# First stretch of a two-block model: row norm, pooling and modulation arranged anew

## The edit

The first norm is taken token by token on the untransposed rows, squares summed on ScalarE and rows scaled on VectorE. The means less the token itself become products of these rows with a band matrix on TensorE; ScalarE applies the gain to the outcome, and the shift only enters the first 16 tokens. All twelve parts of the modulation are summed on VectorE, in another order, each column set used as soon as it is there. The second norm's squares are added in pairs on GpSimd and the rest on TensorE. The gain and shift of that norm's lower half come ahead of the first slab, those of its upper half (parts 8 and 9) ahead of the second, and parts 10 and 11 are summed in the MLP. The lines that come new, cut to the core:

```diff
+        seen = (row <= at) & (at < row + w)
+        for first in range(2):
+            count = np.minimum(at + 1, w) if first == 0 else w
+            bands[:, first, g] = np.where(seen, np.float32(1) / np.asarray(count, np.float32), 0) - (row == at)
...
+ADA_ORDER = (2, 0, 3, 1, 4, 5, 6, 8, 7, 9, 10, 11)
+ADA_SLOT = (0, 1, 2, 3, 0, 1, 2, 3, 0, 2, 1, 3)
...
+    def modulation(i):
+        g, slot = ADA_ORDER[i], ADA_SLOT[i]
+        if slot in ADA_SLOT[:i]:
+            before = max(n for n in range(i) if ADA_SLOT[n] == slot)
+            sy.wait_ge(sem("ada_columns"), before + 1)
+        sy.dma_start(m.ada_ring[:, slot], t["ada_w"][0, :, 512 * g:512 * g + 512]
+                     .rearrange("(k p) n -> p k n", p=P)).then_inc(sem(f"ada_in{slot}"), 16)
+    modulation(0)
+    for j in range(4):
+        sy.dma_start(m.x_rows[:, j], t["x"][0, P * j:P * j + P]).then_inc(sem(f"x_in{j}"), 16)
+    for i in range(1, 8):
+        modulation(i)
...
+        if s == 0:
+            modulation(8)
+            modulation(9)
+        elif s == 1:
+            modulation(10)
+            modulation(11)
+        elif s == SLABS["w_out"]:
...
+    def windows(k):
+        g = k // 2
+        if k < 4:
+            te.wait_ge(sem("x_copied"), k + 5)
+        else:
+            te.wait_ge(sem("windows_copied"), k - 3)
+        for j in range(4):
+            if k == 0:
+                te.wait_ge(sem("x_normed"), j + 1)
+            n = P + 16 if j < 3 else P
+            mm = te.matmul(bank[:, k % 4, P * j:P * j + n], m.xn[:, j, P * k:P * k + P], m.bands[:, min(j, 1), g, 0:n],
+                           start=j == 0, stop=j == 3, skip_group_check=True)
+        mm.then_inc(sem("windows_full"), 1)
+    def ada_sums(i):
+        g, slot = ADA_ORDER[i], ADA_SLOT[i]
+        te.wait_ge(sem("ada_step"), 8 * i + 8)
+        if i >= 2:
+            te.wait_ge(sem("mod_made"), i - 1)
         for c in range(4):
+            a = m.ada_ring[:, slot, 0, P * c:P * c + P] if i < 10 else m.ada1_acc[:, 2 * (i % 2) + c // 2, P * (c % 2):P * (c % 2) + P]
+            mm = te.matmul(bank[:, 6 + i % 2, 4 * g + c:4 * g + c + 1], a, ones[:, 0:1], start=True, stop=True)
+        mm.then_inc(sem("ada_columns"), 1)
+    def mix_pool(o):
+        g, n = o // 2, o % 2
+        if o == 0:
+            te.wait_ge(sem("pool_w_in"), 16)
+        if n == 0:
+            te.wait_ge(sem("pooled_scaled"), 2 * g + 2)
+        if o % 4 == 0:
+            te.wait_ge(sem("pooled_made"), o // 4 + 1)
+        if o < 4:
+            te.wait_ge(sem("windows_copied"), o + 5)
+        elif o > 4:
+            te.wait_ge(sem("x_mixed"), o - 4)
+        b = o if o < 4 else (5, 0, 1, 2)[o - 4]
+        for k in range(2):
+            mm = te.matmul(bank[:, b], m.pool_w[:, g, k, P * n:P * n + P], m.pooled[:, 2 * g + k], start=k == 0, stop=k == 1)
+        mm.then_inc(sem("pool_full"), 1)
...
+    ada_sums(0)
+    for k in range(DT):
+        windows(k)
+        if k == 5:
+            ada_sums(1)
...
+    ada_sums(2)
+    for o in range(3):
+        mix_pool(o)
+    ada_sums(3)
     mix_pool(3)
+    ada_sums(4)
+    mix_pool(4)
+    mix_pool(5)
+    ada_sums(5)
+    mix_pool(6)
+    mix_pool(7)
+    te.wait_ge(sem("table_made"), MILESTONE["table_made"])
+    for p in range(4):
+        if p == 2:
+            ada_sums(6)
+        te.wait_ge(sem("squares_paired"), p + 1)
+        for j in range(4):
+            mm = te.matmul(bank[:, 4, j:j + 1], m.pooled[:, 2 * p, P * j:P * j + P], m.mean_ones[:, 0:1], start=p == 0 and j == 0,
+                           stop=p == 3, skip_group_check=True)
+    mm.then_inc(sem("meaned"), 1)
     def mlp(layer, norm, next_norm, u_hi, u_lo, sq, beside=None):
...
+                    def after_k(kk):
+                        if k == 0 and kk == 2:
+                            ada_sums(8)
+                    starting = layer == 0 and half == 0 and g == 0
                     slab(s + k, group, m.h_hi[:, 4 * k:4 * k + 4], m.h_lo[:, 4 * k:4 * k + 4], k == 0, k == 1,
+                         before_k if half == 0 and g == 0 else None, before_n, k_outer=starting,
+                         after_k=after_k if starting else None)
+                    if starting and k == 0:
+                        ada_sums(9)
+                if layer == 0 and half == 0 and g == 2:
+                    ada_sums(10)
+                    ada_sums(11)
...
+    for j in range(4):
+        se.wait_ge(sem(f"x_in{j}"), 16)
+        se.activation(m.xn[:, j], m.x_rows[:, j], ACT.Square, accum_out=m.x_ms[:, j:j + 1]).then_inc(sem("x_summed"), 1)
+    se.wait_ge(sem("x_summed"), 4)
+    se.activation(m.x_ms[:, :], m.x_ms[:, :], ACT.Sqrt, scale=1.0 / D, bias=m.eps[:, 0:1]).then_inc(sem("x_rooted"), 1)
     for k in range(DT):
         se.wait_ge(sem("x_turned"), k + 1)
+        se.activation(m.xT[:, k], bank[:, k % 4], ACT.Copy).then_inc(sem("x_copied"), 1)
+    se.wait_ge(sem("band_summed"), MILESTONE["band_summed"])
+    se.activation(m.band_sums[:, :, :].rearrange("p g t -> p (g t)"), bank[:, 4, 0:64], ACT.Copy).then_inc(sem("band_sums_copied"), 1)
+    for h in range(2):
+        for k in range(4 * h, 4 * h + 4):
+            se.wait_ge(sem("windows_full"), k + 1)
+            se.activation(m.pooled[:, k], bank[:, k % 4], ACT.Copy).then_inc(sem("windows_copied"), 1)
+        if h:
+            se.wait_ge(sem("looked_up"), MILESTONE["looked_up"])
...
+        se.wait_ge(sem(f"mix_gain{h}"), MILESTONE[f"mix_gain{h}"])
+        for k in range(4 * h, 4 * h + 4):
+            se.wait_ge(sem("windows_copied"), k + 1)
+            se.activation(m.pooled[:, k], m.pooled[:, k], ACT.Copy, scale=m.gain[:, k:k + 1]).then_inc(sem("pooled_scaled"), 1)
...
+    def ada(i, ks=range(8)):
+        slot = ADA_SLOT[i]
+        acc = m.ada_ring[:, slot, 0] if i < 10 else m.ada1_acc[:, 2 * (i % 2):2 * (i % 2) + 2].rearrange("p a n -> p (a n)")
+        for k in ks:
+            if k == 0:
+                ve.wait_ge(sem(f"ada_in{slot}"), 16 * ADA_SLOT[:i + 1].count(slot))
+                ins = ve.tensor_scalar(acc, m.ada_ring[:, slot, 0], m.c_act[:, 0:1], None, ALU.mult)
+            else:
+                ve.wait_ge(sem("ada_step"), 8 * i + k)
+                ins = ve.scalar_tensor_tensor(out=acc, in0=m.ada_ring[:, slot, k], scalar=m.c_act[:, k:k + 1], in1=acc,
+                                              op0=ALU.mult, op1=ALU.add)
+            ins.then_inc(sem("ada_step"), 1)
+    def mod(i):
+        a = 4 * ADA_ORDER[i]
+        ve.wait_ge(sem("ada_columns"), i + 1)
+        ve.tensor_tensor(m.mod[:, a:a + 4], bank[:, 6 + i % 2, a:a + 4], m.vec[:, VEC_AT["ada_b"] + a:VEC_AT["ada_b"] + a + 4],
+                         ALU.add).then_inc(sem("mod_made"), 1)
+        ve.wait_ge(sem("mod_made"), i + 1)
+    def gains(at, scale_at, norm_at, n=8):
+        return ve.scalar_tensor_tensor(out=m.gain[:, at:at + n], in0=m.mod[:, scale_at:scale_at + n], scalar=1.0,
+                                       in1=m.vec[:, norm_at:norm_at + n], op0=ALU.add, op1=ALU.mult)
+    def mix_gain(h):
+        gains(4 * h, 8 + 4 * h, VEC_AT["norm_mix_g"] + 4 * h, 4).then_inc(sem(f"mix_gain{h}"), 1)
+    def shifted(h):
+        if h == 0:
+            ve.wait_ge(sem("band_sums_copied"), MILESTONE["band_sums_copied"])
+        part = m.band_shift[:, 4 * h:4 * h + 4]
+        n = own.on(ve.tensor_tensor(part.rearrange("p (g k) t -> p g k t", k=2),
+                                    m.band_sums[:, 2 * h:2 * h + 2].unsqueeze(2).broadcast_to([P, 2, 2, 16]),
+                                    m.mod[:, 4 * h:4 * h + 4].rearrange("p (g k) -> p g k", k=2).unsqueeze(3).broadcast_to([P, 2, 2, 16]),
+                                    ALU.mult))
+        ve.wait_ge(own.sem, n)
+        ve.wait_ge(sem("pooled_scaled"), 4 * h + 4)
+        head = m.pooled[:, 4 * h:4 * h + 4, 0:16]
+        ve.tensor_tensor(head, head, part, ALU.add).then_inc(sem("pooled_made"), 1)
+    def mixed_in(h):
+        a = VEC_AT["pool_scale"] + 4 * h
+        name = f"pool_gain{h}"
+        ve.tensor_tensor(m.gain[:, 32 + 4 * h:36 + 4 * h], m.mod[:, 16 + 4 * h:20 + 4 * h], m.vec[:, a:a + 4], ALU.mult).then_inc(sem(name), 1)
+        ve.wait_ge(sem(name), MILESTONE[name])
+        for o in range(4 * h, 4 * h + 4):
+            ve.wait_ge(sem("pool_full"), o + 1)
+            ve.wait_ge(sem("x_copied"), o + 1)
+            b = o if o < 4 else (5, 0, 1, 2)[o - 4]
+            ve.scalar_tensor_tensor(out=m.xT[:, o], in0=bank[:, b], scalar=m.gain[:, 32 + o:33 + o], in1=m.xT[:, o],
+                                    op0=ALU.mult, op1=ALU.add).then_inc(sem("x_mixed"), 1)
...
+    first_steps, last_steps = range(4), range(4, 8)
+    ve.wait_ge(sem("silu_made"), MILESTONE["silu_made"])
     ada(0)
+    ve.wait_ge(sem("x_rooted"), MILESTONE["x_rooted"])
+    n = own.on(ve.reciprocal(m.x_ms[:, :], m.x_ms[:, :]))
+    ve.wait_ge(own.sem, n)
+    for j in range(4):
```

(185 more changed lines are left out.)

193 lines of the change are left out of this document (20 added, 173 removed).

## The computation

```python
c_act = jax.nn.silu(c)
mod = c_act @ ada_w[0] + ada_b[0]                  # 1024 x 6144
sh1, sc1, g1, sh2, sc2, g2 = jnp.split(mod, 6, axis=-1)
h = rmsnorm(x, norm_mix_g[0]) * (1.0 + sc1) + sh1
# pool_mixer: four groups of 256 columns, windows 2, 4, 8, 16
#   pooled = mean of the last min(t + 1, win) tokens - h
#   y = (pooled @ pool_w[group]) * pool_scale
x = x + g1 * pool_mixer(h, pool_w[0], pool_scale[0])
h = rmsnorm(x, norm_mlp_g[0]) * (1.0 + sc2) + sh2
x = x + g2 * (jnp.square(jax.nn.relu(h @ mlp_w1[0])) @ mlp_w2[0])
```

## Baseline

| | |
|---|---|
| time, median of 3 | 1905.17 us (1902.21 to 1905.22) |
| profiled execution | 1902.54 us, span 1900.9 us |
| busy, whole span | PE 1801.9, DVE 1038.5, ACT 642.2, POOL 92.5 us |
| 0 to 140 us: PE, DVE, ACT, POOL busy | 79.41, 99.63, 29.46, 35.97 us |

### Profiler output for the unedited kernel

How to read it: one execution, slowest core, us unless ns; L and a number is a source line. 1 busy time by engine, 2 the same in 40 slices (tenths; PEclk the granted TensorE clock), 3 DMA queues, 4 the chain that set the end, 5 groups by cost and what they waited for, 6 DMA issues and landing times. The chain is left out here.

```text
span 1900.9 us, 21595 instructions
## 1 busy us (share of the span) xinstructions
PE 1801.9 (95%) x8894; PEld 1464.2 (77%) x8894; DVE 1038.5 (55%) x1334; ACT 642.2 (34%) x813; POOL 92.5 (5%) x99
## 2 busy tenths in 40 slices
PE   5659999999999899999999998999899999999998
PEld 2228888888778778888888786787788888888887
DVE  5875575467744554224346567555656642456634
ACT  2124311332233343123334632334544431244422
POOL 2400010001000000000000011011000000000000
PEclk8669999999899999999999998999999999999999
DMA  9722375246322222323323241002232322322321
GB/s 374 279 77 89 109 244 201 91 141 237 129 89 89 89 89 89 111 89 95 106 89 94 72 111 40 7 2 67 76 113 89 109 91 89 109 91 92 108 89 67
DMA packets 123953, 210.14 MB, mean 111 GB/s; under 512 B 14045, under 2 KB 48501, under 8 KB 123856
## 3 DMA queue, kind: packets, MB, share of 16 engines
q1 hardware_dynamic: 114944, 174.94, 27.9%
q0 software_dynamic: 8240, 31.01, 4.7%
q10 hardware_dynamic: 672, 2.82, 0.4%
HBM read 205.58 MB, written 4.73 MB: 111 GB/s over the span
## 5 line engine op out<-in xcount | busy, mean ns | idle before, releaser
L1708 DVE TENSOR_TENSOR w_lo<-raw,w_hi 128x2048 fp32r<-128x2048 f32 x138 | 316.4, 2292 | 485.2 <-ACT w_hi L1227 485.0
L1227 ACT ACTIVATE w_hi<-raw 128x2048 fp32r<-128x2048 f32 x138 | 263.9, 1913 | 597.1 <-PE bank L546 571.6
L546 PE MATMUL bank<-h_hi,w_hi 128*128 128x512 f32 x736 | 291.7, 396 | 6.0 <-DVE h_lo L1755 5.1
L546 PE MATMUL bank<-h_lo,w_hi 128*128 128x512 f32 x736 | 288.5, 392 | 0.0
L546 PE MATMUL bank<-h_hi,w_lo 128*128 128x512 f32 x736 | 288.1, 391 | 0.0
L546 PE MATMUL bank<-u_hi,w_hi 128*128 128x512 f32 x512 | 200.7, 392 | 0.0
L546 PE MATMUL bank<-u_hi,w_lo 128*128 128x512 f32 x512 | 199.4, 389 | 0.0
L546 PE MATMUL bank<-u_lo,w_hi 128*128 128x512 f32 x512 | 199.2, 389 | 0.0
L546 PE MATMUL bank<-f_hi,w_hi 128*128 128x512 f32 x496 | 193.0, 389 | 0.0
L546 PE MATMUL bank<-f_lo,w_hi 128*128 128x512 f32 x496 | 193.0, 389 | 0.0
L546 PE MATMUL bank<-f_hi,w_lo 128*128 128x512 f32 x496 | 192.9, 389 | 0.0
(11 more groups left out here) (381 smaller groups left out, 2438.5 us busy)
## 6 DMA issues: line engine op xcount, KB each, us to landing
raw<-in_mlp_w SPq DMA_DIRECT2D x128, 512.0 KB, 4.6
raw<-in_w_ffn_up SPq DMA_DIRECT2D x64, 512.0 KB, 4.5
ada_ring<-in_ada_w POOLq DMA_DIRECT2D x24, 1024.0 KB, 5.5
ada_ring<-in_ada_w SPq DMA_DIRECT2D x9, 2048.0 KB, 11.7
raw<-in_w_ffn_down SPq DMA_DIRECT2D x32, 512.0 KB, 4.7
raw<-in_w_in SPq DMA_DIRECT2D x20, 512.0 KB, 4.5
raw<-in_sgu_w_in SPq DMA_DIRECT2D x16, 512.0 KB, 4.8
x_rows<-in_ada_w SPq DMA_DIRECT2D x3, 2048.0 KB, 10.1
```

What stands on the lines that cost most here:

```text
L546: mm = te.matmul(bank[:, n], a, b, start=first and k == 0 and j == 0, stop=last and k == 3 and j == 2, skip_group_check=s == SLABS["ffn"] + 1)
L1227: se.activation(m.ring(s)[0], m.raw[:, slot], ACT.Copy).then_inc(sem("hi_made"), 1)
L1708: ve.tensor_tensor(lo, m.raw[:, slot], hi.bitcast(F32), ALU.subtract).then_inc(sem("lo_made"), 1)
```

## Measured

Change in run time: -1.8%.

The changed kernel takes 1869.45 us (median of 4 runs, 1868.63 to 1870.18), the kernel before 1903.69 us beside it (1900.9 to 1905.22): 34.2 us less, a ratio of 0.9816 with a 95% interval of 0.9804 to 0.9827. The profiled execution after has a span of 1868.1 us and a mean granted clock of 0.974; before, 1900.9 us and 0.967.

The account below looks back on a forecast made before the run. VectorE was taken to bound the stretch ahead of the first MLP: first matmul 48 us sooner, 37 us left after the first group, some 2 us lost later, about 35 us remaining, so 1870 us, between 1856 and 1887.

Parts of the forecast that it names:

- The sum up to the first matmul: VectorE's work ahead of the first MLP matmul, added up from about 18 us: matmul near 89 us, 48 us sooner.
- eight sums: Modulation sums on VectorE ahead of the first MLP matmul: 6.0 us each, making 48 us.
- row scalings: Four row scalings on VectorE ahead of the first MLP matmul: about 3 us.
- eight additions of pool and residual: On VectorE ahead of the first MLP matmul: 0.75 us each, making 6 us.
- all the rest: Ahead of the first matmul: small columns and semaphores 5 us, waits and paired squares 4, diagonal, split and first norm tile 5.
- The 18 us: Start of VectorE's sums: about 18 us, where the vectors are there.
- The second half of the norm: Ahead of the second weight slab: waits for two more sums (12 us), a split and gains; slab starts near 110 us.
- the end of the first group at 124: First MLP group on TensorE: ends near 124 us, where before its 96 matmuls ended near 161 us.
- the forecast 37: Lead over the kernel before at the end of the first MLP group: 37 us.
- The price of the last two sums inside the MLP: Last two modulation sums, now in the first MLP: some 2 us, together with the common end of the four tiles.
- The common end: Common end of the four tiles in the first MLP: some 2 us, together with the last two sums.
- The way to a slower kernel: Pooling chain makes VectorE wait some 5.5 us at each of eight sums, 44 us: 1914 us; chance of slower 0.03.

## Looking back

### Why the forecast total held, though two of its steps missed

**The main cause.** VectorE bounds the stretch up to the first MLP (it is what releases the first MLP matmul in both kernels), and the change takes time off VectorE's way there: that matmul starts at 84.04 us instead of 136.87, and the kernel ends 34.2 us sooner (1869.45 us against 1903.69). The two numbers differ because part of the lead is given back inside the MLP. Two parts of the gain were shown by runs of their own; of a third, runs show the size but not which piece of the change makes it:

- *Some 12.6 us: VectorE no longer shares the stretch with GpSimd's additions of the first norm and the windows.* With all 17 of these additions cut to one column and every instruction of VectorE left at its size, the kernel before took 1892.28 us instead of 1904.88, and the seven steps of a sum fell to the same length everywhere (752 ns each; before, 968 to 981 on the mean). The opposite on the changed kernel: ten GpSimd additions that nobody reads made it 16.2 us longer (1885.65 us). Not all of the slowing is gone: four additions of squares that the change gives to GpSimd still lengthen the steps, to 796 ns on the mean. The Trainium skill, page "SBUF — State Buffer", section "Who interferes with whom", says that a VectorE instruction with two inputs in SBUF contends with a GpSimd instruction that reads SBUF, over a shared pair of ports that is held like a lock, and that one with at most one such input does not, as long as it stays out of VectorE's two-port modes. The trace agrees for two inputs: beside GpSimd, such operations took 2.62 and 2.11 us instead of 0.22 and 0.16, while one that reads a bank and a tile kept its 0.15 us. The multiply at the head of a sum has one tile as input and still took 2.58 us instead of 0.48; whether it ran in a two-port mode no run shows.
- *Some 9.5 us: four of the twelve sums stand behind the first matmul.* With all twelve ahead of it and their loads moved forward (a wait of 2.24 us for one load stayed), the changed kernel took 1878.91 us, so 24.4 us of the gain are there without the late place. The first matmul moved by 30.0 us between these two kernels (114.00 and 84.04), the end by only 9.5 (10.1 by the ratios to the kernel before): with all twelve ahead TensorE reached the second product of the MLP 89.6 us behind its first matmul and never waited, with four sums late it took 107.6 us.
- *The rest is some 12 us (34.2 less 12.6 less 9.5).* Two runs stand at its ends: the kernel before with GpSimd's additions cut (1892.28 us) and the changed kernel with all twelve sums ahead (1878.91 us) lie 13.4 us apart. Which pieces make it is accounted for from the traces and was not run. Up to the first matmul VectorE has lost 17 us of norm and pooling work (15.3 us of it are eight subtractions 5.6, four window products 4.9 and seven additions of squares 4.8), has gained 2.7 us of row scalings and 0.9 of shifts, and waits less: for the vectors 5.5 us instead of 15.8, for the pooling matmuls 1.2 instead of 4.5, for the sums over partitions nothing instead of 4.1, though for the loads of the modulation's parts 6.9 instead of 4.4. With all twelve sums ahead this is set against three more sums, 18 us at 6.0. Earlier vectors alone bring nothing to the kernel before: with the new order of loads put into it, the first sum started at 11.36 us instead of 21.01, the next one waited 9.23 us for its own load, and the kernel took 1903.68 us, a ratio of 0.9995 (0.9984 to 1.0006).

**The sum up to the first matmul was right but for its start.** The forecast let the sums begin at about 18 us and gave them and the rest 71 us, so 89. They began at 12.76 us and the rest took 71.3 (84.04 less 12.76). Its terms stood as follows: eight sums 48.5 us for 48, row scalings 2.7 for 3, eight additions of pool and residual 5.6 for 6, and all the rest (small operations, waits, the norm) 14.5 for 14. The mis-sized term is the start. The 18 us were read from the kernel before, where VectorE copied the vectors at 17.27 us behind other loads; after, it copied them at 6.80 and the first sum waited for its own load until 12.76. The change in the order of loads was in the diff and was left out of the sum. In the kernel before an early start was eaten up by the next load; after, the seven sums behind the first waited for a load only 1.65 us in all.

**The second half of the norm came as forecast, from that earlier start.** The forecast had the second slab at 110 us, behind two more sums, and the end of the first group at 124. They came at 104.89 and 117.89, both 5 to 6 us early. So 52.8 us of lead over the kernel before at the first matmul became 43.8 at the end of the first group, which is two slabs of 48 matmuls (161.65 less 117.89), not the forecast 37. Those 9 us can be read off: 6.5 us between the end of the first slab (98.35) and the start of the second, and 2.1 us because the second slab started at the slow clock (13.0 us for its 48 matmuls; 10.9 at full pace, as 172.53 less 161.65 before); 0.4 remain in the first slab. The granted clock was 0.66 on the mean between 100 and 110 us: behind the idle stretch the second slab's matmuls took 0.77 and 0.63 us at 1.2 GHz, and 0.39 later at 2.4 GHz.

**The price of the last two sums inside the MLP was put at 2 us and was 8.5.** The forecast's 2 us were to cover these sums and the common end of the first four output tiles. The lead fell from 43.8 us to 35.3 between the third slab and the first matmul of the second product. The common end has no part in it: with all twelve sums ahead and the same order of tiles, TensorE took 65.28 us from the third slab to that matmul, as it did before the change. VectorE works in a fixed order, and the first of the two sums (its steps at 125.46 took 5.48 us) stood ahead of VectorE's half of the split that the fourth slab needs, whose other half was done at 126.03: TensorE waited 4.35 us at 133.28 and started again at the slow clock, which makes 6.2 us of lead by the fifth slab (43.8 to 37.6). The 16 small matmuls of the two last parts then took 1.84 us of TensorE's own time, most of the other 2.3. Before, TensorE ran through these slabs without a gap, so each of these waits counts in full there.

The two misses cancelled, by luck: 6.8 us of lead too little at the end of the first group (37 for 43.8) against 6.5 too few for the late sums (2 for 8.5). The forecast's 35 us and the measured 34.2 agree because of that, and the mechanism (sums on VectorE ahead of the first matmul) is what the runs confirm, not every term.

**The way to a slower kernel did not occur.** The forecast's other side had the pooling chain hold up VectorE by 5.5 us at each of eight sums. VectorE waited 1.2 us in all for the pooling matmuls: in TensorE's fixed order they were done while VectorE was still adding the next part.

**Open.** The lead is 35.3 us behind the late sums, 32.8 at the end of the profiled spans and 34.2 by the medians. The two traces show where the 2.5 us go: late in the kernel the lead is still 35.3 us (the same matmul stands at 1057.09 us before and at 1021.78 after), and in the attention and recurrent stage behind it falls to 31.9 (1222.68 less 1190.79). The change leaves TensorE's instructions there as they were; why they took longer is not shown, and no run was made for it.

### What to carry to other kernels

Where one engine bounds a stretch, count its instructions up to the first use of its results and also their lengths: here the steps of the sums took some 976 instead of 752 ns because of GpSimd's additions beside them, and taking those away was worth 12.6 us with no instruction of VectorE removed. Moving work behind the first matmul pays only as far as it doesn't stand ahead of something the matmuls need soon: four sums moved out brought the first matmul 30.0 us forward and the end 9.5, and the sum placed ahead of a weight split cost TensorE 4.35 us of idling and a start at the slow clock, 6.2 us together. A load queue is a fixed order too: check for each load what the ones ahead of it wait for, as a load that waited for its place in a ring held the next slab back and made VectorE idle for 23.79 us.

### What was unexpected of the hardware

- Beside unbroken GpSimd additions of two SBUF tiles, VectorE's instructions with two SBUF inputs went nearly one for one with GpSimd's: ten additions took 26.84 us, and beside them three steps of a sum took 8.22 us and four 8.98, which is 2.2 to 2.7 us each instead of 0.75. An operation of four columns took 2.11 us there and one of 64 columns 2.62, so in these rows the number of instructions counts and not their width. In the kernel before, with GpSimd 60% busy, the same steps took 1.43 us (10.01 by seven).
- An early start of the first sum was worth nothing while the parts were still arriving: with the order of loads changed alone in the kernel before, the second sum waited 9.23 us for its part, and all waits for parts grew from 4.4 to 14.3 us.
